# ScalarE's function tables loaded by hand, router weights loaded during the mixers, the delta rule's state scaled on GpSimd

### What does this kernel compute?

```python
def gated_deltanet_mixer(x, w_in, conv_w, a_log, dt_bias, norm_g, w_out):
    p = x @ w_in
    qkv, z, b, a = jnp.split(p, C_SPLITS, axis=-1)
    qkv = jax.nn.silu(causal_depthwise_conv(qkv, conv_w))
    ...
    beta = jax.nn.sigmoid(b.astype(F32))
    g = -jnp.exp(a_log.astype(F32)) * jax.nn.softplus(a.astype(F32) + dt_bias)
    o = chunk_gated_delta_rule(q, k, v, g, beta)
    o = rms_norm(o, norm_g, C_NORM_EPS) * jax.nn.silu(z.reshape(bn, s, C_VHEADS, C_DV).astype(F32))
    return o.reshape(bn, s, C_V_W).astype(x.dtype) @ w_out
...
    # chunk_gated_delta_rule: 4 chunks of 64 tokens, 16 heads of 128 x 128
    def step(state, inp):
        u_c, w_c, q_c, k_c, a_c, gl = inp
        v_new = u_c - jnp.einsum('bhcd,bhde->bhce', w_c, state)
        o = jnp.einsum('bhcd,bhde->bhce', q_c, state) + jnp.einsum('bhij,bhje->bhie', a_c, v_new)
        state = state * gl[..., None, None] + jnp.einsum('bhcd,bhce->bhde', k_c, v_new)
        return state, o
...
def moe_ffn(x, router_w, router_b, ...):
    scores = jax.nn.sigmoid((h @ router_w).astype(F32))
    choice = scores + router_b
    ...   # 8 of 64 experts for each of 256 tokens, by the best 4 of 8 groups
    return routed + swiglu(h, sh_gate, sh_up, sh_down)
...
    for layer in range(DEPTH):   # 2
        m = attn_rwkv_mixer(...) if layer % 2 == 0 else gated_deltanet_mixer(...)
        x = layer_norm(DN_ALPHA * x + m, ln1_g, ln1_b)
        x = layer_norm(DN_ALPHA * x + moe_ffn(x, ...), ln2_g, ln2_b)
```

### What was edited?

ScalarE's table loads were placed automatically; now each is written out (`table`), and one set holds both exp and ln. The tiny logarithm that used to stand ahead of each layer norm is gone. The router's weights and bias have a place of their own beyond the mixers' tiles, and GpSimd starts their load inside the mixer ahead. In the delta rule GpSimd multiplies the state by its decay, as four products for each of the second and third chunks; ScalarE only scales the outputs. VectorE's and ScalarE's work at the end of M1 has another order, and TensorE turns the outputs of the first two chunks ahead of the last chunk's attention.

```diff
 MIX_ARENA = 20016
+ROUTER_AT = 17408
...
 gate_r = take(TT, PCOLS)
-rb = take(NE)
-router_w = take(KT, NE)
 cnt = take(2)
...
 shT = take(2, SEQ)
-assert at <= MIX_ARENA, at
+assert at <= ROUTER_AT, at
+
+router_w = area(ROUTER_AT, KT, NE)
+rb = area(ROUTER_AT + KT * NE, NE)
...
+
+def table(name):
+    nc.scalar.preload_act_table_set(name)
+
+LOG_EXP, SILU, SIGMOID = "natural_log_exp_and_others", "silu_and_others", "sigmoid_and_others"
...
+def router_loads(pool, k):
+
+    pfx = f"l{[st for st in stages if st[0] == 'E'][k][1]}_"
+    pool.dma_start(router_w, a[pfx + "router_w"].rearrange("(p k) e -> p k e", k=KT)).then_inc(S["router_in"], 16)
+    pool.dma_start(rb, a[pfx + "router_b"].partition_broadcast(P)).then_inc(S["router_in"], 16)
+
...
+    if len(stages) > 1:
+
+        pool.wait_ge(S["XT_ready"], 24)
+        router_loads(pool, 0)
     pool.wait_ge(S["rwkv_out"], 2)
...
     unit_out(12)
+    table(SIGMOID)
     act.wait_ge(S["mixed_units"], 7)
...
                bias=cols[:, 14 + 4 * r + t:15 + 4 * r + t]).then_inc(S["decay_exp"], 1)
+    table(LOG_EXP)
     inv_root(act, kk_norm, "kk")
...
-    pool.wait_ge(S["w1_done"], NC)
+    for c in (1, 2):
+        for q in range(2):
+
+            pool.wait_ge(S["qS_done"], 2 * (c - 1) + q + 1)
+            for par in range(2):
+                t = St[:, par, 4 * q:4 * q + 4, :]
+                TTg(t, t, spread(glb[:, par, c, 4 * q:4 * q + 4], 2, [P, 4, P]), ALU.mult).then_inc(S["state_scaled"], 1)
     split_low(pool, nc.gpsimd, "M1", M1_UNITS)
...
     split_low(pool, nc.gpsimd, "M1", M1_UNITS + 1)
+    if len(stages) > 1:
+
+        pool.wait_ge(S["av_done"], 8)
+        router_loads(pool, SOLVE1)
     for u in (4, 6):
...
         queries(1)
+        if c == 3:
+            turn_outs(0)
+            turn_outs(1)
         for q in range(2):
...
             attend(c, q, vnew[:, c % 2])
-    turn_outs(0)
-    turn_outs(1)
...
         if u == 4:
+            table(LOG_EXP)
             gates()
+            table(SILU)
         act.wait_ge(S["unit_done"], U0 + u + 1)
...
             split_high(act, "M1", u + 2)
+        if u == 1:
+            table(SILU)
         if 1 <= u <= 16:
...
         if u == 6:
+            table(LOG_EXP)
             act.wait_ge(S["gate_products"], 2)
...
             A_(kd, kd, ACT.Exp).then_inc(S["gate_exp"], 1)
+            table(SILU)
         if u in (11, 15):
...
+            table(LOG_EXP)
             inv_root(act, norm_pair, "qk1" if u == 11 else "qk3", 2)
+            table(SILU)
         if u == 20:
+            table(LOG_EXP)
             for c in range(NC):
...
                 A_(Ed[:, chunk(c), :], ps[:, 4 + (c + 2) % 4, :].rearrange("p (n i) -> p n i", n=KH), ACT.Exp).then_inc(S["seg_exp"], 1)
+            table(SILU)
+    table(LOG_EXP)
     for q in range(8):
...
             last.then_inc(S["qS_read"], 1)
-            if c < 3:
-                for par in range(2):
-                    for p in range(4 * q, 4 * q + 4):
-                        last = nc.scalar.mul(St[:, par, p, :], St[:, par, p, :], glb[:, par, c, p:p + 1])
-                last.then_inc(S["state_scaled"], 1)
         if c == 1:
...
         elif c == 2:
+            squared(1)
+            inv_root(act, o_ms[:, 0:2, :], "gdn0")
             split_high(act, "M1", M1_UNITS)
-            squared(1)
-        else:
-            inv_root(act, o_ms[:, 0:2, :], "gdn0")
...
-    act.wait_ge(S["wS_done"], 6)
-    split_high(act, "M1", M1_UNITS + 1)
     squared(2)
...
         outs_high(i)
+    act.wait_ge(S["wS_done"], 6)
+    split_high(act, "M1", M1_UNITS + 1)
+    outs_high(2)
     squared(3, 0)
     squared(3, 1)
+    outs_high(3)
     inv_root(act, o_ms[:, 2, :], "gdn1")
-    for i in range(2, 4):
-        outs_high(i)
     inv_root(act, o_ms[:, 3, 0:4], "gdn2")
...
             return
-        dve.wait_ge(S["state_scaled"], 2 * had + 2 * (c - 1) + q + 1)
+        dve.wait_ge(S["state_scaled"], 2 * had + 4 * (c - 1) + 2 * q + 1)
         tt_(St[:, 0, quad(q), :], St[:, 0, quad(q), :], bank(q), ALU.add).then_inc(S["state_even"], 1)
+        dve.wait_ge(S["state_scaled"], 2 * had + 4 * (c - 1) + 2 * q + 2)
         tt_(St[:, 1, quad(q), :], St[:, 1, quad(q), :], bank(2 + q), ALU.add).then_inc(S["state_odd"], 1)
...
         outputs(0, q)
-    for c in range(1, NC):
+    for c in (1, 2):
         for q in range(2):
             new_values(c, q)
-        if c == 2:
-            head_sums(0)
-        if c < 3:
-            for q in range(2):
-                state_update(c, q)
-        else:
-            head_sums(1)
-            mean_squares(o_ms[:, 0:2, :])
+        for q in range(2):
+            state_update(c, q)
         for q in range(2):
             outputs(c, q)
+        if c == 1:
+            head_sums(0)
+    head_sums(1)
+    mean_squares(o_ms[:, 0:2, :])
+    for q in range(2):
+        new_values(3, q)
     for c in range(2):
         head_scaled(c, "gdn0")
+    gated_out(0)
+    gated_out(1)
+    outs_low(0)
+    gated_out(2)
+    for q in range(2):
+        outputs(3, q)
+    outs_low(1)
+    gated_out(3)
     head_sums(2)
     mean_squares(o_ms[:, 2, :])
-    for i in range(2):
-        gated_out(i)
+    outs_low(2)
     for q in range(2):
...
         mean_squares(o_ms[:, 3, quad(q)])
-    for i in range(2, 4):
-        gated_out(i)
-        outs_low(i - 2)
-    for i in range(2, 4):
-        outs_low(i)
+    outs_low(3)
     head_scaled(2, "gdn1")
...
             mixer_params[st](pool)
-        else:
-            if i:
-
-                pool.wait_ge(S["ln_done"], 2 * i)
-            pool.dma_start(router_w, a[pfx + "router_w"].rearrange("(p k) e -> p k e", k=KT)).then_inc(S["router_in"], 16)
-            pool.dma_start(rb, a[pfx + "router_b"].partition_broadcast(P)).then_inc(S["router_in"], 16)
+        elif i == 0:
+            router_loads(pool, 0)
         if i:
...
-    def load_ln_table():
-
-        nc.scalar.activation(unused[:, :], cst[:, C_ONES:C_ONES + 1], ACT.Ln)
-
+    table(LOG_EXP)
     for i, st in enumerate(stages):
...
             mixer_act[st](act)
-            load_ln_table()
             inv_root(act, rstd[:, :], "ln_" + st)
...
                              ).then_inc(S["exp_scores"], 1)
+        table(SILU)
         act.wait_ge(S["shared_up"], k + 1)
...
             expert_loop("over_", O_ITERS, 0)
-        load_ln_table()
+        table(LOG_EXP)
         inv_root(act, rstd[:, :], "ln_" + st)
```

More of the change, by code:

```diff
@@ L160, in build_program @@
         rstd = sb("ln_rstd", [P, TT])
-        unused = sb("unused", [P, 1])
         with aliases():
```

### What did one profiled run look like?

The page is one execution under the profiler, slowest core; times in us unless marked ns, Lnnn a source line. Parts: engine busy times, 40 slices in busy tenths (PEclk is TensorE's granted clock), DMA queues, the critical chain, the costliest instruction groups (busy, mean ns, idle before and its releaser), DMA issues.

```text
span 1726.5 us, 30037 instructions
## 1 busy us (share of the span) xinstructions
PE 1578.5 (91%) x12396; PEld 999.2 (58%) x12396; DVE 718.4 (42%) x1107; ACT 411.0 (24%) x626; POOL 111.5 (6%) x93
## 2 busy tenths in 40 slices
PE   5888959999999999996988999596999999999996
PEld 5876827454444545446988999475454544445452
DVE  2694545222222322227877454735432222223224
ACT  3353220111111111114555422731011111111111
POOL 1003400000000000002000160220000000000000
PEclk8998968999999999997989999797999999999998
DMA  9310064999999999993432002208599999999993
GB/s 319 123 50 2 4 234 187 376 417 410 410 416 412 414 415 411 416 404 125 145 122 74 2 4 96 103 15 333 215 416 409 410 415 412 417 412 414 414 412 128
DMA packets 102643, 470.89 MB, mean 273 GB/s; under 512 B 10080, under 2 KB 11248, under 8 KB 69280
## 3 DMA queue, kind: packets, MB, share of 16 engines
q1 hardware_dynamic: 100480, 463.21, 67.2%
q0 software_dynamic: 2080, 6.45, 1.2%
HBM read 468.58 MB, written 1.05 MB: 272 GB/s over the span
## 4 chain that ended last, share of the span: by engine, by line
PE 84%; DVE 8%; ACT 4%; DMA 2%; issue 1%; SPq 0%; POOL 0%; DVEq 0%; ACTq 0%
PE ps L1952 26%; PE ps L1972 13%; PE ps L328 9%; PE ps L1923 7%; PE ps L1996 7%; PE ps L494 5%; PE ps L1397 3%; PE ps L692 2%; PE ps L2066 2%; PE ps L1964 2%; PE ps L669 1%; DMA wide_ring<-in_l_w_in 1%; DMA arena<-in_l_router_b 1%; PE ps L2058 1%; PE ps L1935 1%
## 5 line engine op out<-in xcount | busy, mean ns | idle before, releaser
L1952 PE MATMUL ps<-wide_ring,arena 128*64 128x512 f32 x2048 | 453.6, 595 | 0.0
L1952 PEld LDWEIGHTS ps<-wide_ring,arena 128*64 128x64 f32 x2048 | 141.4, 137 | 265.1 <-issue 261.2
L1972 PE MATMUL ps<-narrow_ring,arena 128*64 128x512 f32 x1024 | 239.3, 598 | 0.0
L328 PE MATMUL ps<-xT_high,w_parts 128*128 128x256 f32 x1120 | 215.0, 292 | 15.9 <-ACT w_parts L304 11.1
L328 PEld LDWEIGHTS ps<-xT_high,w_parts 128*128 128x128 f32 x1120 | 181.9, 197 | 18.6 <-issue 12.2
L2268 DVE TENSOR_TENSOR y_parts<-ps,y_parts 128x512 fp32r<-128x512 f32 x128 | 88.2, 689 | 196.5 <-ACT y_parts L2140 196.5
L2136 ACT ACTIVATE arena<-ps 128x256 f32<-128x256 f32 x64 | 24.6, 384 | 563.4 <-PE ps L1952 563.4
L1923 PEld LDWEIGHTS ps<-one_hots,h_parts 128*128 128x128 f32 x1024 | 132.0, 189 | 34.0 <-issue 24.3
L1996 PE MATMUL ps<-y_parts,one_hots_turned 128*128 128x512 f32 x512 | 146.0, 406 | 0.8 <-DVE y_parts L2268 0.8
L1972 PEld LDWEIGHTS ps<-narrow_ring,arena 128*64 128x64 f32 x1024 | 67.8, 136 | 132.9 <-issue 132.2
L1923 PE MATMUL ps<-one_hots,h_parts 128*128 128x256 f32 x1024 | 140.0, 285 | 2.9 <-DVE one_hots L2236 2.9
(11 more groups left out here) (356 smaller groups left out, 1665.2 us busy)
## 6 DMA issues: line engine op xcount, KB each, us to landing
wide_ring<-in_l_exp_gate SPq DMA_DIRECT2D x128, 1024.0 KB, 9.5
wide_ring<-in_l_exp_up SPq DMA_DIRECT2D x256, 512.0 KB, 11.0
narrow_ring<-in_l_exp_down SPq DMA_DIRECT2D x128, 1024.0 KB, 15.9
wide_ring<-in_l_w_in SPq DMA_DIRECT2D x37, 512.0 KB, 5.5
wide_ring<-in_l_w_in SPq DMA_DIRECT2D x18, 1024.0 KB, 8.6
wide_ring<-in_l_w_out SPq DMA_DIRECT2D x12, 512.0 KB, 4.9
wide_ring<-in_l_w_out SPq DMA_DIRECT2D x6, 1024.0 KB, 7.9
ln_gain<-in_l_ln_g POOLq DMA_DIRECT2D x4, 512.0 KB, 6.7
```

What stands on the lines that cost most here:

```text
L328: last = nc.tensor.matmul(ps[:, u % 4, half * 256:(half + 1) * 256], lhsT, rhs, start=(n == 0), stop=(n == 3 * KT - 1))
L1952: last = mm(ps[64 * e:64 * e + 64, 4 + p, :], hTe[:, p, kt, 64 * e:64 * e + 64], gu_view((wide0 + 2 * p + e) % RING, kt), start=(kt == 0), ...
L1972: last = mm(ps[64 * e:64 * e + 64, 6 + h, :], turned[:, p, j * P + 64 * e:j * P + 64 * e + 64], narrow[:, slot, j * D + h * 512:j * D + h ...
```

### How long did it take before?

| what | value |
|---|---|
| time, median of 3 runs | 1727.9 us (1727.74 to 1729.15) |
| profiled execution: time, span | 1728.33 us, 1726.5 us |
| granted TensorE clock, mean | 0.95 of full speed |
| TensorE, VectorE, ScalarE, GpSimd busy | 91%, 42%, 24%, 6% |
| layer norm before E0 done, logits begin | 252.17, 259.98 |
| layer norm before E1 done, logits begin | 1181.99, 1190.40 |
| second chunk of M1: ScalarE's products | 1075.47 to 1082.29 |
| first and last output projection of M1 | 1116.28 to 1169.30 |

### What did the forecast say?

Chains between ScalarE, VectorE, TensorE and a small load were taken to bound the kernel where the change acts, not throughput. Terms 3.8 + 2 + 5.1 + 1.5 + 11.4 + 11 = 34.8 us, taken as 34, gave 1694 us, range 1684 to 1706.

### Faster or slower?

Faster: a run takes 1.7% less time than it did.

The kernel takes 1697.9 us (median of 4 runs, 1697.1 to 1698.0) against 1727.8 us before (1725.7 to 1729.2): a ratio of 0.983, 95% interval 0.981 to 0.984. That is 29.9 us less, where 34 were forecast.

What follows compares the result with a forecast made beforehand.

Steps and rivals of the forecast that it cites:

- Router weights: Ahead of both expert stages: with the load issued earlier, the logits start some 5.7 us sooner, twice: 11.4 us.
- Tables in the layer norms: Each of the four layer norms loses one table load between its logarithm and its exponential: 5.1 us.
- Tables in the first mixer: Between sigmoids and decay exponentials one load of four remains: 3.8 us; tanh and sigmoid pair and group norm may give 2 us.
- Tables in the second mixer's projections: Half of the table loads there go, mostly beneath TensorE: 1.5 us.
- State scaled on GpSimd: Delta rule: GpSimd's four products take about 3.9 us beside ScalarE, 2.5 us less in each of two chunks.
- End of the delta rule: Last chunk's states to first output projection, 22 us: table loads gone and VectorE work earlier and interleaved take 6 us off.

### Why was the prediction right, and which of its steps were not?

The kernel became 29.9 us faster (1727.8 to 1697.9 us); 34 us had been forecast, in a range that holds the time. The main cause is two waits taken from the chain between engines, that for the router weights and those for the table loads, and runs that put each back alone show it: with the router weights loaded after the layer norm again the kernel takes 1712.3 us (14.4 us more), and with automatic table loads 1709.2 us (11.3 us more). The two differences can't simply be added, as the second holds 4.6 us of a lower TensorE clock in stretches away from the table loads, 3.3 us of it where the router weights' wait acts too. The delta rule is the third part: its stretch became 6.2 us shorter.

The forecast's sum is closer than its terms. Of the 31.2 us between the two traces about 24 came by the ways that it names (3.8 us of loads in the first mixer, 1.5 us in the norms, 1.3 us in the second mixer's projections, 10.9 us of waiting for the router weights, 6.2 us in the delta rule). Most of the other 7 us is TensorE at a higher granted clock, which the forecast put at nothing. That the two misses partly cancel is luck.

- **Router weights: forecast 11.4 us, found 10.9 us of waiting and a clock that follows it.** Before, TensorE sat between turning x and the logits until a load of 7.46 us (6.86 us ahead of the first expert stage) had landed; after, the logits start 2.8 and 2.5 us after the norm instead of 7.8 and 8.4 us. The forecast took TensorE's own work as fixed, and it was not. Ahead of the second expert stage the 32 products of the logits went from 7.06 to 3.79 us and the shared expert's 64 from 15.63 to 13.89 us: the granted clock stood at 0.50 (1.2 GHz) after the wait and at 1.00 (2.4 GHz) without it. Put back, the wait brought the 7.06 us back. Ahead of the first expert stage the logits ran at 0.50 in both kernels, and there the stretch of logits, shared expert and routing became 1.4 us longer. Even at the second stage it is no fixed gain: of six kernels with early router weights four had logits of 3.79 us, but with automatic tables they took 4.95 us and the shared expert 16.05 us, and with two of GpSimd's subtractions cut the logits took 5.07 us.
- **Tables in the layer norms: forecast 5.1 us, found 1.5 us.** This step failed. The load of 1.28 us between the logarithm and the exponential stood in the chain of waits in all four norms, and was counted in full. But VectorE was subtracting the mean from both halves of the tokens (0.67 and 0.77 us) at the same time. With the load gone, that subtraction is the chain, and each norm is shorter by 0.4 us only.
- **Tables in the first mixer: forecast 5.8 us, of which 3.8 us came from the tables.** The three loads ahead of the decay exponentials gave 3.84 us as counted. The other 2 us, from tanh and sigmoid in one set and from the group norm, failed: neither is on the chain. The second sigmoids wait for a product of TensorE and not for that load. They start at 117.27 us, with automatic tables at 118.60 us, but those 1.3 us were there before the load: TensorE's products ahead of it begin at 111.72 and 113.05 us. The group norm's part of the chain takes 12.1 us with either tables. So the attention scores begin 5.8 us sooner than before, which is the forecast's figure by luck. The chunk of 32 score products behind them then took 16.92 instead of 15.74 us, and 4.2 us are left at the norm.
- **Tables in the second mixer's projections: forecast 1.5 us, found 2.7 us of a stretch that became 4.4 us shorter.** One load on the chain (1.28 us between root and next unit) is near the forecast. Without it TensorE's wait there is 1.30 us and no longer 2.62 us (with automatic tables), and its next 96 products ran at a clock of 1.00 in 11.39 us; before they took 12.77 us. The remaining 1.7 us lie ahead of this point and are not the tables': with tables by hand and late router weights that part took 133.5 us, with automatic tables 133.2 us, in the changed kernel 130.9 us.
- **State scaled on GpSimd: forecast 5 us for two chunks, found 3.8 to 5.8 us.** GpSimd's four products took 4.04 us beside ScalarE, where 3.9 us had been worked out, and from chunk to chunk pass 7.5 us instead of 10.3 us. With ScalarE scaling again the delta rule takes 45.6 us, with GpSimd 39.8 us; in the old order of work it is 45.6 against 41.8 us. VectorE is not slowed: its additions there take one operand from PSUM and stay at 0.69 us.
- **End of the delta rule: forecast 6 us, found 2.1 us.** This step failed too. From the end of the last chunk's products with the state to the first output projection pass 17.1 us, before 19.3 us. Put back alone, the automatic tables cost 1.4 us there and the old order 2.0 us; with ScalarE scaling the states the delta rule takes 45.6 us in either order. The forecast counted the loads taken away and the work started early, and not what GpSimd does in the same microseconds. VectorE's subtractions with both operands in SBUF stand still while GpSimd subtracts in SBUF: 2.57 and 3.15 us instead of 0.69 us. With those two GpSimd subtractions cut to a sliver they take 0.69 and 0.76 us, and the delta rule falls from 39.8 to 35.5 us. The kernel before paid this as well (a VectorE operation of 128x8 took 2.87 instead of 0.17 us), so it is no new loss; it is what this new order did not remove.

That such operations block each other is what the Trainium skill says in SBUF — State Buffer, in its section Who interferes with whom: the pair of ports shared by VectorE and GpSimd is a lock held for a whole instruction, and a VectorE instruction with two SBUF inputs contends with a GpSimd instruction that reads SBUF. The trace agrees: 3.15 us against 0.69 us, and no delay for operations with a PSUM operand.

The Trainium skill, in ScalarE: Activation LUTs, section What ACT_TABLE_LOAD costs, gives about 2.66 us for a switch of sets, of which 1.28 us are the load and the rest a drain. Here the measurement differs: the load shows as 1.28 us and the next operation starts 1.29 us after it began, so only the 1.28 us were to be gained. With the page's figure the three loads of the first mixer would have given 8.0 us, an estimate, where 3.84 us came.

What stays open: how much the order alone is worth in the whole time. The kernel with the old order spreads by 7 us from run to run (1695.8 to 1702.5 us), more than the 2 us in question. No trace shows in which stretch that spread arises. Open too is why the changed kernel's first increments of the delta rule ran at a clock down to 0.50 and those of the other kernels did not (1.6 us), and why the first part of the second mixer's units ran at different clocks in kernels whose work there is the same.

### What carries over to other kernels?

A table load, or any wait that ends last, is worth only the distance to the wait behind it: look at what the next engine does during it before counting it in full, as with the 1.28 us that gave 0.4 us. A weight that needs nothing from the stage ahead should be on its way before that stage ends, and the TensorE work right behind the removed wait may run at twice the clock. Before work goes to GpSimd, or VectorE's order is changed around it, mark which VectorE operations there have both operands in SBUF: those waited for GpSimd here, those that read PSUM did not. One small VectorE operation with a single input waited as well (the last section).

### What did the runs show of the hardware that was not expected?

- The granted clock of TensorE behind a wait of a few microseconds can set as much time as the wait itself: 5.0 us against 5.9 us ahead of the second expert stage. Before the change it had risen to 0.77 while x was turned, fell to 0.65 in the 4 us without work that followed, and the logits ran at 0.50:

```profile
1182.00:1186.00 4.00, 1.94 (x8) 1.57 (x8) 1.39 (x2) 0.58 (x1) 2.12 (x4) 0.77 1.00 414
1186.00:1190.00 4.00, 0.00 (x0) 0.00 (x0) 0.00 (x0) 0.00 (x0) 0.00 (x0) 0.65 1.03 412
1190.00:1194.00 4.00, 3.60 (x17) 3.63 (x18) 0.00 (x0) 0.00 (x0) 0.00 (x0) 0.50 1.02 409
```

- A VectorE operation of 8 columns, 0.17 us long elsewhere, cost 2.87 us where it fell into a GpSimd subtraction: it ended at 1108.30, where GpSimd's ended at 1108.28 (kernel before). It has one tensor as its input, in SBUF. A reduction of 128x1024 with its input in SBUF ran beside the same subtraction and took its usual 1.22 us.

```profile
1104.18 1.22 DVE L1686 TENSOR_REDUCE arena<-arena 128x8 f32<-128x1024 f32 x1 [0.39 <-ACT arena L1496]
1105.43 2.87 DVE L1689 TENSOR_SCALAR arena<-arena 128x8 f32<-128x8 f32 x1
...
1103.33 4.95 POOL L309 TENSOR_TENSOR wo_low<-wide_ring,wo_high 128x2048 fp32r<-128x2048 f32 x1 [4.22 <-ACT wo_high L304]
```
